# Retention's forward pass starts two slots earlier, over the end of its backward pass

### What does this kernel compute?

```python
def step(state, inp):
    qc, kc, vc = inp
    scores = jnp.einsum('bqhd,bkhd->bhqk', qc, kc) * decay
    intra = jnp.einsum('bhqk,bkhe->bqhe', scores, vc)
    cross = jnp.einsum('bqhd,bhde->bqhe', qc, state) * q_decay[None, :, :, None]
    new = (state * chunk_decay[None, :, None, None]
           + jnp.einsum('bkhd,bkhe->bhde', kc * k_decay[None, :, :, None], vc))
    return new, intra + cross
...
o_f, s_f = retention_scan(q, k, v, log_gamma[0], s0_f)
o_b, s_b = retention_scan(q[:, ::-1], k[:, ::-1], v[:, ::-1], log_gamma[1], s0_b)
o = o_f + o_b[:, ::-1]
```

### What does the change do?

The forward pass starts two slots earlier (FORE 16 for 18) and the stage has 36 slots. Backward products now go to banks 3 and 4, beside the scores, so that bank 2 is free for the transposes. `turn_ret(0)` no longer waits for the backward pass. `scores_ret` of tiles 0, 1 and 2 waits until `back_state` of slots 15, 16 and 17 has read its product, where before only tile 0 waited, once for all. In slots 16 and 17 PE does its third pair of `fill` steps ahead of the scores instead of behind the outputs.

```diff
-FORE, BACK_SLOTS = NT, 2 * NT + 2
+FORE = NT - CT
+BACK_SLOTS = FORE + NT + 2
...
-                outer(ret.bkd[:, b], ret.braw[:, b, GW:2 * GW], 2 + b).then_inc(ret.bkv_done, 1)
+                outer(ret.bkd[:, b], ret.braw[:, b, GW:2 * GW], 3 + b).then_inc(ret.bkv_done, 1)
...
-                if j == 0:
-                    pe.wait_ge(ret.bs_ready, l * NT + NT - 1)
...
-                if j == 0:
-                    pe.wait_ge(ret.bs_ready, l * NT + NT)
+                if j + FORE - 1 < NT:
+                    pe.wait_ge(ret.bs_ready, l * NT + j + FORE)
...
                 if m < NT:
                     back_ret(m)
+                if FORE <= m < NT:
+                    fill(2)
                 if 1 <= j + 1 < NT:
                     scores_ret(j + 1)
...
-                fill(2 * (more and m > 0))
+                if not FORE <= m < NT:
+                    fill(2 * (more and m > 0))
...
-                    back_state(ret, m, 2 + m % 2, ret.dec[:, D_PAIR + 2:D_PAIR + 4])
+                    back_state(ret, m, 3 + m % 2, ret.dec[:, D_PAIR + 2:D_PAIR + 4])
```

### What did one profiled run look like?

One profiled execution on the slowest core, in us unless ns is written; L12 is line 12 of the kernel. 1 busy time (PEld: TensorE's weight loads), 2 busy tenths in 40 slices (PEclk: granted clock), 3 DMA queues, 4 the chain that ended last, 5 costly groups with the idle time before them and its releaser, 6 DMA issues.

```text
span 3647.1 us, 70999 instructions
## 1 busy us (share of the span) xinstructions
PE 3494.6 (96%) x27041; PEld 2527.6 (69%) x27041; DVE 2819.9 (77%) x5662; ACT 1266.4 (35%) x3545; POOL 520.7 (14%) x798
## 2 busy tenths in 40 slices
PE   6998999999999998999999999999999999979998
PEld 5887888778864465555578878887888545655554
DVE  4666577647988999999955766784589799989996
ACT  3421333334431122444453123333344212224443
POOL 0210000100001255100000010001000015620000
PEclk9999999999999998999999999999999999979999
DMA  7443121232233334333432131213313333343332
GB/s 258 138 159 102 61 82 53 95 96 76 74 112 119 119 115 161 119 105 105 143 123 86 64 103 62 77 49 124 92 61 102 108 118 119 126 159 105 105 108 88
DMA packets 247264, 389.39 MB, mean 107 GB/s; under 512 B 30576, under 2 KB 175184, under 8 KB 246800
## 3 DMA queue, kind: packets, MB, share of 16 engines
q1 hardware_dynamic: 179600, 233.19, 20.7%
q0 software_dynamic: 39968, 122.30, 8.9%
q10 hardware_dynamic: 27360, 29.36, 2.6%
HBM read 264.42 MB, written 122.25 MB: 106 GB/s over the span
## 4 chain that ended last, share of the span: by engine, by line
PE 78%; DVE 15%; issue 3%; SPq 2%; DMA 1%; ACT 1%; DVEq 0%; POOL 0%; ACTq 0%; POOLq 0%
PE ps L1249 32%; PE ps L1653 14%; PE ps L1297 9%; PE ps L1436 4%; PE ps L1418 4%; PE ps L1405 3%; PE ps L1606 2%; DVE e_t L2382 2%; PE ps L1568 2%; PE ps L1409 2%; DVE e_t L2368 1%; PE ps L1471 1%; PE ps L1631 1%; PE ps L1365 1%; DVE ret_qd L2676 1%
## 5 line engine op out<-in xcount | busy, mean ns | idle before, releaser
L1249 PE MATMUL ps<-w_sb,s_t 128*128 128x256 f32 x3456 | 841.2, 386 | 26.3 <-DVE row_t L2292 13.6
L1249 PEld LDWEIGHTS ps<-w_sb,s_t 128*128 128x128 f32 x3456 | 630.6, 192 | 126.5 <-DVE s_t L2314 25.9
L1249 PE MATMUL ps<-w_sb,hT 128*128 128x256 f32 x2592 | 635.8, 385 | 3.8 <-ACT hT L1802 2.3
L1653 PE MATMUL ps<-wo_sb,mT 128*128 128x512 f32 x1152 | 534.4, 603 | 2.6 <-ACT mT L2049 2.6
L1297 PE MATMUL ps<-w_sb,hT 128*128 128x512 f32 x1152 | 528.5, 601 | 0.5 <-issue 0.3
L1249 PEld LDWEIGHTS ps<-w_sb,hT 128*128 128x128 f32 x2592 | 474.3, 192 | 72.9 <-issue 10.9
L2292 DVE TENSOR_TENSOR row_t<-ps,p_t 128x256 f32<-128x256 f32 x324 | 136.9, 423 | 350.9 <-PE ps L1249 347.0
L1297 PEld LDWEIGHTS ps<-w_sb,hT 128*128 128x128 f32 x1152 | 207.9, 190 | 213.8 <-issue 209.2
L1653 PEld LDWEIGHTS ps<-wo_sb,mT 128*128 128x128 f32 x1152 | 206.0, 190 | 206.8 <-issue 196.6
L1053 POOL DMA_DIRECT2D projected<-row_t x216 | 117.8, 546 | 1500.7 <-DVE row_t L2372 904.0
L1825 ACT ACTIVATE p_t<-ps 128x256 f32<-128x256 f32 x324 | 124.4, 384 | 542.7 <-PE ps L1249 540.1
(11 more groups left out here) (265 smaller groups left out, 5852.1 us busy)
## 6 DMA issues: line engine op xcount, KB each, us to landing
projected<-row_t POOLq DMA_DIRECT2D x288, 256.0 KB, 2.4
w_sb<-in_w_in ACTq DMA_DIRECT2D x40, 512.0 KB, 5.3
hg_raw<-projected SPq DMA_DIRECT2D x72, 256.0 KB, 4.4
out_streams<-y_t POOLq DMA_DIRECT2D x36, 512.0 KB, 4.8
wa<-in_w_ada SPq DMA_DIRECT2D x10, 1536.0 KB, 8.1
hg_braw<-projected SPq DMA_DIRECT2D x108, 128.0 KB, 2.5
hg_raw<-projected SPq DMA_DIRECT2D x36, 384.0 KB, 3.3
mx_t<-mixed SPq DMA_DIRECT2D x36, 384.0 KB, 5.6
```

Of the source, the lines that this page charges most:

```text
L1249: mm = nc.tensor.matmul(ps[:, (u.run + k) % 2, 0:HB], x[:, c], w_blk[:, at[w], c * HB:(c + 1) * HB], start=opens and c == 0, stop=(c == KH ...
L1653: mm = nc.tensor.matmul(ps[:, 6 + g, :], mT[:, t % 2, k, :], wo_sb[:, k, g * GRP:(g + 1) * GRP], start=(k == 0), stop=(k == KC - 1))
```

### What were the times without the change?

| | |
|---|---|
| median of 3 runs | 3651.34 us (3649.44 to 3654.25) |
| the profiled execution | 3649.23 us, its span 3647.1 us |
| busy share of the span | PE 96%, DVE 77%, ACT 35%, POOL 14% |
| chain that ended last | PE 78%, DVE 15%, issue 3% |
| TensorE's granted clock, mean | 0.978 |

### Did it help?

Change in run time: +0.20%.

| | before | after |
|---|---|---|
| median | 3652.3 us (19 runs, 3645.2 to 3657.3) | 3660.0 us (19 runs, 3650.7 to 3666.3) |
| profiled execution | 3649.2 us | 3654.8 us |

The ratio is 1.0020, 95% interval 1.0012 to 1.0028: 7.7 us slower, between 4.4 and 10.2. The forecast was 3654 us, 2.8 more than before. In a second comparison, with the later experiments on one chip, the ratio was 1.0012 (1.0003 to 1.0021). The change costs some 4 to 8 us.

A forecast was written before the change was run, and what follows sets the result against it. DVE was taken to set the end of the stage. Per layer -5.7 + 4.4 + 5.4 - 3.6 + 0.9 = +1.4 us, +2.8 in all on a median of 3651.3: 3654 us, range 3642 to 3664.

The forecast's parts named there:

- the ledger: Sum of DVE's idle time and stretched operations per layer, from slot 14 on: +1.4 us per layer, +2.8 in all.
- New waits in slots 16 and 17: PE waits for `back_state` ahead of the scores, then DVE ahead of `centred_ret`: +4.4 us per layer (0 to 5.5).
- Idle that goes: DVE's idle time at slots 14, 18 to 20 and 35 and for a store disappears: -5.7 us per layer.
- The 3.26 us at the first scores: DVE's wait for the first scores, now in slot 15, was to stay, since DVE has nothing to fill it.
- Two more rotations under filled slots: Two more POOL rotations stretch DVE's operations in filled slots, 2.7 us each: +5.4 us per layer (2.2 to 7.6).
- DVE sets the end of the stage: DVE's back-to-back work from slot 20 on decides when HGRN2's forward pass starts; the basis for counting DVE time.
- The tail: Slots 31, 32 and the levels lose rotation stretch: -3.6 us per layer; some 25 us from slot 32's `centred_ret` to first mask.
- The 3.84 us at slot 32: A DVE wait in the hand-overs with PE at the tail, forecast to stay at slot 32.
- the new wait at the end: DVE waits between the last level's keys and the first mask, partly covered by own work: +0.9 us per layer (0 to 1.5).
- A: Rival, faster: waits of slots 16 and 17 covered, slot 32 gives its full 3.8; -5.3 us per layer, 3641 us; chance 0.27.
- B: Rival, slower: stretch compounds, each of sixteen filled-slot rotations costs 3.1 us for 2.7; +7.4 per layer, 3666 us; chance 0.23.
- C: Rival, nothing moves: waits go but the next stage's loads hold its start; 3651 us, inside the ledger's 0.5 chance.

The follow-up runs named there:

- e2: The changed kernel with DVE's `back_state` ahead of the gates in slots 16 and 17; 3649.1 us, ratio 0.9990 to the kernel before.
- e11: e2's kernel measured again, beside the changed kernel on one chip; 3646.3 us, ratio 0.9979 (changed kernel there 3657.0 us, 1.0012).
- e4: e2 with ACT squaring retention's last two tiles ahead of HGRN2's decays, turns and keys; 3641.8 us, ratio 0.9963.
- e5: The changed kernel with PE's two moved projection steps of slots 16 and 17 back behind the outputs; 3668.5 us, ratio 1.0037.
- e8: The changed kernel with POOL's two sine products per rotation cut to one column in sixteen, except each layer's first two tiles; 3653.4 us, ratio 1.0000.
- e12: The changed kernel with four projection steps instead of two ahead of the scores in slots 16 and 17; 3652.4 us, ratio 0.9998.
- e6: e2 with the load of HGRN2's third tile issued earlier on SP; 3643.7 us, ratio 0.9970.
- e7: e2 with the edits of e6 and e4 together; 3641.7 us, ratio 0.9962.

### Why was the prediction right, and where it was not?

**The forecast.** +2.8 us was forecast and +7.7 (4.4 to 10.2) measured, +4.1 by the stages. Time and range held, the sign of the ledger too. But two terms in it were wrong and partly made up for each other, so the closeness of the time is in part luck.

**New waits in slots 16 and 17: place and cause right, size too small.** PE waits for `back_state` in slot 16, 2.24 or 2.25 us in all four layers, and DVE for PE. In slot 17, where the same was forecast, PE waits 2.75 us in two of the four, 0.87 in one and not at all in one. The ledger had 2.2 us of DVE for each slot. The first profile shows 3.84 + 2.64 us in layer 0 and 2.33 + 3.23 in layer 1, with 1.74 in slot 18 behind them; the second adds up to 7.3 and 5.8. The mean, 6.7 us, lies above the term's upper end of 5.5. The 2.1 us for PE's way from the scores to the outputs' end were read at full clock, and where the clock stayed full DVE's wait was 2.33, as forecast; at half clock the way takes 3.65 us and the wait 3.84. By e2 the waits and what follows cost 7.0 us per layer, where +4.4 stood.

**Idle that goes.** The rotations' earlier start filled slot 14 as said. The small waits of slots 18 to 20 went in layer 0; in layer 1 slot 18 has 1.74. The 3.26 us at the first scores, which was to stay, is 1.57 or 1.58 us in all four layers with the change; but it is 1.57 in layer 1 of the kernel before too, and 3.1 to 3.3 in layers of e11, e4, e5 and e8, so no run shows that the change moved it. Slot 35 and the store are gone.

**Two more rotations under filled slots: the step that failed.** "I conclude that DVE sets the end of the stage" was read from small waits of DVE, and the rotation was then priced by DVE's stretch, 2.7 us each. e8 takes about a sixth of the stretch away and the pair stays. The stretch is there (5.8 us a pair by DVE's groups in the window above against the shortest length of each operation, 2.9 per rotation, near the ledger's 2.7; six pairs from tile 2 on take 22.01 us each, for the 22.25 read from five), but PE needs the 22.0 us anyway. The row given for its cause does not show which came first: POOL's product starts 1.40 us behind the 128x4 operation (1425.96 and 1424.56). What two slots of overlap really cost is read from e2: its slots 16 and 17 take 23.1 us, for 16.0 of a backward pair.

**The tail: right.** 24.5 and 25.3 us remain, some 25 forecast. The 3.84 us at slot 32 stayed (3.10 and 3.76). The wait for ACT's square behind HGRN2's keys was foreseen and is there (2.45 and 3.19); the new wait at the end is 0.60 and 0.71 (0.9 forecast).

**The sum without the waits** was 1.4 - 4.4 = -3.0 us per layer; e2 gives -4.9 (348.2 for 353.2). So the overlap is worth more than the ledger had, and its waits cost more: -4.9 + 7.0 = +2.0 against -3.0 + 4.4 = +1.4.

**The rivals.** A (faster, waits covered) is what e2 makes of the kernel: -5.3 per layer forecast, -4.9 found in the stage; by the median it is not 3641 but 3649 (e2) and 3646 (e11). "Gates stand ahead of `back_state`", given against it, is the line that decides. B (stretch compounds) was not borne out: the pairs are 22.0 us and e8 shows them not to depend on the stretch. C did not occur.

### What carries over to other kernels?

Where the last stage of one pass is overlapped with the first of the next through shared banks, look at what stands ahead of the read that frees the bank: here two short reads, one of them behind a 3.35 us reciprocal, turned a gain of 5 us per layer into a loss of 2, and moving one call gave it back. Two engines that are both over 97% busy cannot be told apart by their small waits; the one that never waits (88.00 of 88.00) sets the pace, and cutting work on the other (e8) or adding useful work to the wait (e12) tells it. Price a PE wait with the slower matmuls that may follow it, not by its length alone.

### What did the runs show of the hardware?

**Behind a wait of about 2 us PE may run at half clock, or not.** The scores of slot 16 run at half clock straight behind a 2.25 us wait in layer 0 (1.12 us) and at full clock behind one of 2.24 in layer 1 (0.71). e12's four steps in slot 17 take 6.39 us behind 2.69 us in layer 0, and 5.40 behind 2.72 in layer 1 (3.70 at full clock). In layer 0 of the kernel before, two steps behind a wait of 1.85 us took 3.32 us, and in layer 1 behind 1.52 us 1.98: that is the 1.7 us between the two sizes of the first scores' wait. But in layer 1 of after's second profile the same two steps took 1.98 us behind 1.91. So the length of the wait alone does not decide it, and what does was not isolated. The rows behind the waits of 1.85 and 1.91 us:

```profile
1256.49 3.32 PE L1297 MATMUL ps<-w_sb,hT 128*128 128x512 f32 x4
```

```profile
3024.53 1.98 PE L1298 MATMUL ps<-w_sb,hT 128*128 128x512 f32 x4
```

**The start-up of HGRN2's forward pass differs by up to 4 us for the same instructions.** The 36 masks take 368.9 us at the least and 372.8 at the most, and in the layers of before, after, e2, e12 and e4 the difference is there by the fifth mask. Windows of the first 24 us behind the first mask of layer 1, before, e2 and e12:

```profile
3237.80:3261.80 24.00, 17.36 (x196) 11.80 (x196) 23.18 (x46) 7.49 (x29) 5.01 (x9) 0.81 0.45 148
```

```profile
3230.10:3254.10 24.00, 17.98 (x178) 12.51 (x179) 21.26 (x45) 7.14 (x27) 4.15 (x8) 0.64 0.50 157
```

```profile
3238.10:3262.10 24.00, 17.63 (x176) 12.25 (x177) 20.58 (x44) 7.15 (x27) 4.20 (x8) 0.54 0.48 157
```

The output projection's six matmuls ahead of the third mask's weights show how the clock gets into the time, before and in e2, layer 1; DVE's wait for the third mask follows in e2:

```profile
3252.49 2.84 PE L1653 MATMUL ps<-wo_sb,mT 128*128 128x512 f32 x6
```

```profile
3246.66 4.97 PE L1652 MATMUL ps<-wo_sb,mT 128*128 128x512 f32 x6
...
3252.81 1.09 DVE L2778 TENSOR_TENSOR hg_w<-ps,keep 128x896 f32<-128x896 f32 x1 [1.91 <-PE ps L1605]
```

They take 5.35 us in e12, with a wait of 2.63 us, and 5.49 in e6, with 1.17. In layer 1, with a clock of 0.81 (before), 0.79 (after, second profile) and 0.73 (e4) the masks take 369.0 us, with 0.67 (after) 370.5, with 0.64 (e2) 372.1, with 0.54 (e12) 372.8. The mean clock of the window is only a rough guide: 0.71 in e6 goes with 371.3 us, 0.68 in e7 and 0.69 in layer 0 of the kernel before with 369.8. Which matmuls fall on the half clock seems to matter as well. What keeps the clock low longer in some layers was not isolated.
